# Both expert tables in one gather, and the value rows summed on VectorE

## The chip, the cores and the metric

The kernel runs on one core of a Trainium2 chip. The time is device microseconds of one execution of the whole program, as the median of three runs. The program is one inference step of a decoder layer: 1024 prompt tokens and 8 sample tokens. Only its last stage, the experts, is changed.

## The reference, cut to what matters

For each token the router has chosen, for each of 8 heads, 16 experts `e` and their gates. An expert is one row of `u` and one row of `v`, each of 1024 fp32 numbers (4 KB). There are 16384 experts.

```python
def one_block(args):
    hb, eb, gb = args                      # tokens x 1024, tokens x 8 x 16, tokens x 8 x 16
    a = jax.nn.gelu(jnp.einsum('td,thkd->thk', hb, u[eb]))
    return jnp.einsum('thk,thkd->td', gb * a, v[eb])
```

The result is multiplied by a gain, added to the residual, and normalised once more (`final_g`) to give `y`.

## The kernel before, in words

`program` runs its stages one behind the other: modulation, norm and projection, the prompt's and the sample's mixers, `merge_and_route`, and then `experts`. Between two stages stands a barrier of all engines. `experts` first does the 8 sample tokens (128 chosen rows each, tokens' experts on the partitions) and then the prompt.

The prompt's work is 8 tiles of 128 tokens (a token on each partition, loop `i`) by 8 heads (loop `h`), 64 heads in all. A head has 16 slots `n`. For a slot, one indirect DMA that GpSimd issues (POOL in the profile, L1534) gathers 128 rows, one for each token, into a buffer of 128 x 1024: into `U[n]` from `peer_u`, into `V[n]` from `peer_v`. A head so takes 16 gathers of U and then 16 gathers of V, each of 512 KB. The 16 slots fall into 4 groups of `GRP` = 4, with one semaphore for each group: `ul` and `vl` tell that a group has landed, `dotted` and `vdone` that a slot may be written again. GpSimd waits for these before each group (L1532).

VectorE (DVE) takes the dot product of each `U[n]` with `h2` (L1663: a multiply with a running sum, which the profile shows as a custom instruction and a short read of the accumulator). After the 16 dots of a head it computes the gelu and the weights `w` on 128 x 16 numbers: four small steps in `gelu_steps` (L1439 to L1442), an exponential on ScalarE (ACT, L1596), and four more small steps (L1670 to L1675). The helper `chained` makes each small step wait for the one ahead of it.

ScalarE then turns each column of `w` into a diagonal matrix `dg` (L1601), and TensorE (PE) multiplies it with `V[n]` and adds the products of all 128 slots of a tile in PSUM (L1577, `acc`). `tail(i)` of the tile's residual and norm runs on VectorE and ScalarE (L1683 to L1691, L1605, L1607) after the first head of the next tile, and ScalarE's queue stores `y` (L1609). SyncE loads `h2` and `x1` of the next tile as soon as `dots_done` and `x2` allow it.

Of the kernel before, what the change touches and what calls it, by code (L numbers as in the profile page):

```python
# [9 lines left out]
BF16 = mybir.dt.bfloat16  # L10
# [4 lines left out]
P = 128  # L15
D = 1024
# [3 lines left out]
NS = 8  # L20
# [1424 lines left out]
def experts(k, misc):  # L1445
# [7 lines left out]
             "staged", "dotted", "g_steps", "g_u", "g_exp", "w", "diag", "vdone", "zero", "tail_t", "t_steps", "y_out", "h2s", "nsel", "tiles_done")  # L1453
    s = {n: k.sem("ex_" + n) for n in names}
    us = [k.sem(f"ex_u_sample{n}") for n in range(NS)]
    vs = [k.sem(f"ex_v_sample{n}") for n in range(NS)]
    ul = [k.sem(f"ex_u_loaded{q}") for q in range(NQ)]
    vl = [k.sem(f"ex_v_loaded{q}") for q in range(NQ)]
    u_dram, v_dram = k.i["peer_u"], k.i["peer_v"]
    with k.phase() as f:  # L1460
        U = [f.sb(f"ex_U{n}", [P, D]) for n in range(NSLOT)]
        V = [f.sb(f"ex_V{n}", [P, D]) for n in range(NSLOT)]
# [22 lines left out]
        with nc.Block() as block:  # L1485
# [27 lines left out]
            @block.gpsimd  # L1513
            def _(pool):

                pool.wait_ge(s["idxT"], 1)
                for n in range(NS):
                    pool.indirect_dma_start(out=U[HALF + n][:, :], out_offset=None, in_=u_dram, in_offset=bass.IndirectOffsetOnAxis(ap=idxT[:, n:n + 1], axis=0)).then_inc(us[n], 16)  # L1518
                    pool.indirect_dma_start(out=V[HALF + n][:, :], out_offset=None, in_=v_dram, in_offset=bass.IndirectOffsetOnAxis(ap=idxT[:, n:n + 1], axis=0)).then_inc(vs[n], 16)


                def head(i, pair, b):

                    h = pair * 2 + b
                    nc.gpsimd.tensor_copy(idx[b][:, :], k.idx[:, bass.ds(i * P + h * NSLOT, NSLOT)]).then_inc(p["staged"], 1)  # L1525
                    pool.wait_ge(p["staged"], i * PH + h + 1)
                    for table, buf, used, loaded in ((u_dram, U, "dotted", ul), (v_dram, V, "vdone", vl)):
                        for n in range(NSLOT):
                            if n % GRP == 0:


                                pool.wait_ge(p[used], (i * PH + h) * NSLOT + n + GRP)  # L1532
                                pool.sem_inc(p["zero"], 1)  # L1533
                            pool.indirect_dma_start(out=buf[n][:, :], out_offset=None, in_=table,  # L1534
                                                    in_offset=bass.IndirectOffsetOnAxis(ap=idx[b][:, n:n + 1], axis=0)).then_inc(loaded[n // GRP], 16)

                with pool.Fori(0, TILES) as i:
                    with pool.Fori(0, PH // 2) as pair:  # L1538
                        for b in range(2):
                            head(i, pair, b)  # L1540

            @block.tensor
            def _(pe):

                pe.sem_inc(p["vdone"], HALF)
# [10 lines left out]
                for n in range(NS):  # L1556
                    pe.wait_ge(vs[n], 16)
# [7 lines left out]
                pe.sem_inc(p["vdone"], NSLOT - HALF)  # L1565
                pe.wait_ge(s["tiles_done"], 2)
                with pe.Fori(0, TILES) as i:
                    pe.wait_ge(p["acc_t"], i + 1)
                    for b in range(2):
                        nc.tensor.matmul(acc[:, b, :], zb[:, :], zr[:, :], start=True, stop=False)  # L1570
                    with pe.Fori(0, PH) as h:
                        for n in range(NSLOT):
                            if n % GRP == 0:
                                pe.wait_ge(vl[n // GRP], (i * PH + h) * (16 * GRP) + 16 * GRP)
                            pe.wait_ge(p["diag"], (i * PH + h) * NSLOT + n + 1)
                            for b in range(2):
                                last = nc.tensor.matmul(acc[:, b, :], dg[:, n, :], V[n][:, b * 512:(b + 1) * 512], start=False, stop=False)  # L1577
                            last.then_inc(p["vdone"], 1)
                    for b in range(2):
                        last = nc.tensor.matmul(acc[:, b, :], zb[:, :], zr[:, :], start=False, stop=True)  # L1580
                    last.then_inc(p["summed"], 1)

            @block.scalar
            def _(act):
# [37 lines left out]
            def _(dve):  # L1622

                dve.sem_inc(p["dotted"], HALF)
                nc.vector.memset(zb[:, :], 0.0).then_inc(s["tiles_done"], 1)
                nc.vector.memset(zr[:, :], 0.0).then_inc(s["tiles_done"], 1)
# [30 lines left out]
                dve.sem_inc(p["acc_t"], 1)  # L1657

                def head(i, h):
                    for n in range(NSLOT):  # L1660
                        if n % GRP == 0:
                            dve.wait_ge(ul[n // GRP], (i * PH + h) * (16 * GRP) + 16 * GRP)
                        nc.vector.tensor_tensor_reduce(out=U[n][:, :], in0=U[n][:, :], in1=h2[:, :], scale=1.0, scalar=0.0, op0=ALU.mult, op1=ALU.add,  # L1663
                                                       accum_out=a[:, n:n + 1]).then_inc(p["dotted"], 1)
                    dve.wait_ge(p["dotted"], (i * PH + h) * NSLOT + 2 * NSLOT)
                    dve.sem_inc(p["dots_done"], NSLOT)
                    link = chained(dve, p["g_steps"], (i * PH + h) * 6)
                    gelu_steps(nc, link, a[:, :], t[:, :], uu[:, :]).then_inc(p["g_u"], 1)
                    dve.wait_ge(p["g_exp"], i * PH + h + 1)
                    link(nc.vector.tensor_scalar_add(uu[:, :], uu[:, :], 1.0))  # L1670
                    link(nc.vector.reciprocal(t[:, :], uu[:, :]))
                    link(nc.vector.tensor_tensor(t[:, :], t[:, :], a[:, :], ALU.mult))
                    gate = k.gate[:, bass.ds(i * P + h * NSLOT, NSLOT)]
                    at_least(dve, p["diag"], (i * PH + h) * NSLOT)
                    nc.vector.tensor_tensor(w[:, :], t[:, :], gate, ALU.mult).then_inc(p["w"], 1)  # L1675

                def tail(i):
                    dve.wait_ge(p["summed"], i + 1)
# [4 lines left out]
                    nc.vector.tensor_tensor(y[:, :], accf, g2m[:, 0, :], ALU.mult).then_inc(p["acc_t"], 1)  # L1683
                    dve.wait_ge(p["acc_t"], i + 2)
# [77 lines left out]
```

## Time and profile before

| | |
|---|---|
| median of 3 runs (lowest, highest) | 6311.56 us (6309.52, 6317.09) |
| span of the profiled execution | 6308.8 us |
| PE busy | 4576.8 us (73%) |
| VectorE busy | 2487.9 us (39%) |
| ScalarE busy | 897.6 us (14%) |
| GpSimd busy | 2370.1 us (38%) |
| read from HBM | 1341.66 MB |

The profiled execution has no time of its own besides its span; the median of the runs is 2.8 us above the span, for what lies around the first and the last instruction. Busy shares are means over stages with different limits. The experts' stage begins near 3240 us and lasts to the end, so it is a little under half of the span.

### The profile page before, as it was taken

How to read it: one execution, taken by the hardware profiler on the slowest of the kernel's cores; microseconds unless marked ns; L12 is line 12 of the kernel's file. 1: busy time of each engine (PE TensorE's matmuls, PEld its weight loads, DVE VectorE, ACT ScalarE, POOL GpSimd, SP SyncE). 2: the span in 40 equal slices, each digit the busy share in tenths (PEclk: the TensorE clock that was granted, in tenths of full speed). 3: DMA queues.
4: the chain of work that ended last, by engine and by line, in shares of the span. 5: the costliest groups of instructions: out<-in, count | busy, mean ns of one | idle time of the engine just before them, and what ended most of it. 6: DMA issues, size and time to landing. Idle time of an engine off the chain costs nothing. (4 is left out here: it accounts for less than half of the span.)

```text
span 6308.8 us, 40559 instructions
## 1 busy us (share of the span) xinstructions
PE 4576.8 (73%) x11996; PEld 2161.0 (34%) x12036; DVE 2487.9 (39%) x5373; ACT 897.6 (14%) x1904; POOL 2370.1 (38%) x2136
## 2 busy tenths in 40 slices
PE   6999999976777767877746657656666566566666
PEld 2444444434444443433212222222222222222222
DVE  2000000004443344799974443443544444444434
ACT  1000000012222210111101011111111111111111
POOL 0000000000000000000037777777777777777776
PEclk8999999987767777988868878878878888788788
DMA  6144434641010033111049999999999999999998
GB/s 238 49 143 142 139 121 142 211 177 50 28 45 37 33 137 147 54 43 39 9 154 338 357 361 366 366 351 368 365 359 369 354 368 366 352 369 356 363 365 302
DMA packets 395337, 1409.24 MB, mean 223 GB/s; under 512 B 39803, under 2 KB 91683, under 8 KB 390500
## 3 DMA queue, kind: packets, MB, share of 16 engines
q0 software_dynamic: 297504, 1083.18, 45.8%
q1 hardware_dynamic: 72118, 272.53, 12.3%
q10 hardware_dynamic: 25664, 52.88, 2.2%
q8 instruction: 29, 0.48, 0.0%
q14 instruction: 22, 0.18, 0.0%
HBM read 1341.66 MB, written 159.08 MB: 238 GB/s over the span
## 5 line engine op out<-in xcount | busy, mean ns | idle before, releaser
L1577 PE MATMUL ex_acc<-ex_V,ex_diag 128*128 128x512 f32 x4096 | 1916.5, 631 | 960.3 <-ACT ex_diag L1601 882.1
L1663 DVE CUSTOM_DVE_ANT_0 ex_U<-ex_U,ex_h 128x1024 f32<-128x1024 f32 x1024 | 1195.5, 1223 | 1560.5 <-DMA ex_U<-in_peer_u,ex_idx 1438.7
L1577 PEld LDWEIGHTS ex_acc<-ex_V,ex_diag 128*128 128x128 f32 x4096 | 827.8, 204 | 2047.1 <-issue 1094.3
L1534 POOL DMA_INDIRECT ex_U<-in_peer_u,ex_idx x1024 | 1178.4, 1151 | 362.3 <-issue 334.8
L1534 POOL DMA_INDIRECT ex_V<-in_peer_v,ex_idx x1024 | 1150.6, 1124 | 312.1 <-issue 308.1
L390 PE MATMUL z_ps<-win,hT 128*128 128x464 f32 x3024 | 1188.0, 554 | 14.6 <-ACT z_stage L372 9.5
L390 PEld LDWEIGHTS z_ps<-win,hT 128*128 128x128 f32 x3024 | 538.9, 179 | 663.0 <-issue 648.5
L1518 POOL DMA_INDIRECT ex_U<-in_peer_u,ex_idxT x8 | 7.6, 949 | 1868.0 <-DVE ex_idxT L1631 1865.9
L466 POOL DMA_DIRECT2D mx_masks<-table_masks x1 | 0.7, 706 | 1362.3 <-POOLq L139 1362.3
L720 DVE TENSOR_SCALAR mx_xb<-mx_O,mx_ab 128x128 f32<-128x128 f32 x32 | 9.0, 344 | 1233.1 <-PE mx_O L533 1233.1
L1596 ACT ACTIVATE ex_u<-ex_u 128x16 f32<-128x16 f32 x64 | 13.8, 216 | 2478.6 <-DVE ex_u L1442 2082.7
L1601 ACT ACTIVATE ex_diag<-misc,ex_w 128x128 f32<-128x128 f32 x1024 | 305.9, 387 | 76.6 <-DVE ex_w L1675 70.7
L372 ACT COPY z_stage<-z_ps 128x464 f32<-128x464 f32 x189 | 102.8, 545 | 1100.1 <-PE z_ps L390 1076.4
L1199 PE MATMUL rt_G<-rt_wO,rt_Tg 128*128 128x512 f32 (+1 forms) x288 | 145.8, 670 | 9.2 <-ACT rt_Tg L1251 9.2
L593 PE MATMUL mx_big<-mx_kT,mx_qT 128*128 128x512 f32 x128 | 91.1, 804 | 77.1 <-DVE mx_kT L741 75.5
L1199 PE MATMUL rt_G<-rt_wQ,rt_Tg 128*128 128x512 f32 (+1 forms) x288 | 128.6, 605 | 9.1 <-ACT rt_Tg L1251 9.1
L798 DVE TENSOR_REDUCE mx_max<-mx_big 128x1 f32<-128x1920 f32 x32 | 69.0, 2158 | 165.4 <-PE mx_big L600 165.4
L1199 PE MATMUL rt_G<-rt_wA,rt_Tm 128*128 128x512 f32 (+1 forms) x288 | 128.1, 604 | 7.9 <-DMA rt_wA<-in_w_branch_a 7.9
L1388 DVE RECIPROCAL rt_gz<-rt_gz 128x2048 f32<-128x2048 f32 (+1 forms) x9 | 116.5, 12946 | 30.4 <-ACT rt_gz L1257 30.4
L614 PE MATMUL mx_T<-misc,mx_P 128*128 128x128 f32 x480 | 69.7, 290 | 62.2 <-DVE mx_PT L811 55.6
L631 PE MATMUL mx_O<-mx_V,mx_PT 128*128 128x128 f32 (+1 forms) x480 | 84.0, 355 | 11.2 <-DVE mx_PT L811 6.7
L1199 PEld LDWEIGHTS rt_G<-rt_wO,rt_Tg 128*128 128x128 f32 (+1 forms) x288 | 57.7, 204 | 92.9 <-issue 80.6
(333 smaller groups left out, 3429.2 us busy)
## 6 DMA issues: line engine op xcount, KB each, us to landing
out_kv_w_sample<-in_cache_kv_w SPq DMA_DIRECT2D x8, 8188.0 KB, 41.6
win<-in_w_in SPq DMA_DIRECT2D x21, 1856.0 KB, 10.1
z_scratch<-z_stage ACTq DMA_DIRECT2D x21, 1856.0 KB
ada<-in_ada_w SPq DMA_DIRECT2D x12, 2048.0 KB, 7.8
ex_U<-in_peer_u,ex_idx POOLq DMA_INDIRECT x1024
ex_V<-in_peer_v,ex_idx POOLq DMA_INDIRECT x1024
out_kv_w_sample<-in_cache_kv_w SPq DMA_DIRECT2D x8, 2044.0 KB, 17.1
mx_zg<-z_scratch SPq DMA_DIRECT2D x8, 1544.0 KB, 7.2
```

The lines of the kernel that those rows point to most:

```text
L372: nc.scalar.copy(zst[u][0:R, t, :], pz[t % NBK][0:R, 0:W]).then_inc(evac, 1)
L390: last = nc.tensor.matmul(pz[t % NBK][0:R, 0:W], hT[:, c, t * P:t * P + R], w[u][:, c, :], start=(c == 0), stop=(c == KD - 1))
L593: nc.tensor.matmul(big[:, b, :], qT[:, 8 + h, :], kT[:, 8 + h, b * 512:(b + 1) * 512], start=False, stop=True)
L614: last = nc.tensor.transpose(Tb[b % 2][:, (j % 4) * P:(j % 4 + 1) * P], Pm[:, j * P:(j + 1) * P], ident)
L631: last = nc.tensor.matmul(OM[h % 2][:, 0:HD], PT[h % 2][:, j, :], vv, start=(j == 0), stop=(j == KT - 1))
L798: nc.vector.reduce_max(mx[:, h:h + 1], sc_all[:, 0:NKEY], AX.X).then_inc(s["max_steps"], 1)
L1199: last = nc.tensor.matmul(G[0:R, bank + b, :], T[:, off + c, 0:R], w[:, c, b * 512:(b + 1) * 512], start=(c == 0), stop=(c == n - 1))
L1388: step(nc.vector.reciprocal(gz[0:R, :], gz[0:R, :]))
L1534: pool.indirect_dma_start(out=buf[n][:, :], out_offset=None, in_=table, in_offset=bass.IndirectOffsetOnAxis(ap=idx[b][:, n:n + 1], axis=0) ...
L1577: last = nc.tensor.matmul(acc[:, b, :], dg[:, n, :], V[n][:, b * 512:(b + 1) * 512], start=False, stop=False)
L1601: nc.scalar.activation(dg[:, n, :], ident, ACT.Copy, scale=w[:, n:n + 1]).then_inc(p["diag"], 1)
L1663: nc.vector.tensor_tensor_reduce(out=U[n][:, :], in0=U[n][:, :], in1=h2[:, :], scale=1.0, scalar=0.0, op0=ALU.mult, op1=ALU.add, accum_out ...
```

## The change

The host lays `peer_u` and `peer_v` side by side as one table `peer_uv` of 16384 rows of 8 KB. A gather brings 128 rows of 8 KB into one buffer `UV[n]` of 128 x 2048, of which `U[n]` and `V[n]` are the two halves. There are 16 gathers in a head in place of 32 (and 8 for the sample tokens in place of 16), and a slot is free again only when its V half has been used (`vdone`).

On VectorE, dots, gelu and weights go group by group: 4 dots, the eight small steps on 128 x 4, and then 4 multiply-adds `sums = V[n] * w[:, n] + sums` (L1659 of the changed kernel), each of which waits for the one ahead of it through `vdone`. The first slot of a tile is a plain multiplication (L1656). The diagonal matrices on ScalarE and the products on TensorE are gone; ScalarE's exponential comes 4 times in a head. `tail(i)` now stands behind the last head of its own tile, on VectorE and on ScalarE.

```diff
-        U = [f.sb(f"ex_U{n}", [P, D]) for n in range(NSLOT)]
-        V = [f.sb(f"ex_V{n}", [P, D]) for n in range(NSLOT)]
+        UV = [f.sb(f"ex_UV{n}", [P, 2 * D]) for n in range(NSLOT)]
+        U, V = [r[:, 0:D] for r in UV], [r[:, D:2 * D] for r in UV]
...
+                    for n in range(NSLOT):
+                        if n % GRP == 0:
+                            if first:
+                                pool.wait_ge(s["sample_free"], n + GRP)
+                            else:
+                                pool.wait_ge(p["vdone"], (i * PH + h) * NSLOT + n + GRP - NSLOT)
+                            pool.sem_inc(p["zero"], 1)
+                        pool.indirect_dma_start(out=UV[n][:, :], out_offset=None, in_=uv_dram,
+                                                in_offset=bass.IndirectOffsetOnAxis(ap=idx[b][:, n:n + 1], axis=0)).then_inc(uvl[n // GRP], 16)
...
-                            for b in range(2):
-                                last = nc.tensor.matmul(acc[:, b, :], dg[:, n, :], V[n][:, b * 512:(b + 1) * 512], start=False, stop=False)
-                            last.then_inc(p["vdone"], 1)
...
-                        act.wait_ge(p["vdone"], (i * PH + h) * NSLOT + n + 1)
-                        nc.scalar.activation(dg[:, n, :], ident, ACT.Copy, scale=w[:, n:n + 1]).then_inc(p["diag"], 1)
...
+                    for q in range(NQ):
+                        quad = slice(q * GRP, (q + 1) * GRP)
+                        dve.wait_ge(uvl[q], (i * PH + h) * (16 * GRP) + 16 * GRP)
+                        for n in range(q * GRP, (q + 1) * GRP):
+                            nc.vector.tensor_tensor_reduce(out=U[n], in0=U[n], in1=h2[:, :], scale=1.0, scalar=0.0, op0=ALU.mult, op1=ALU.add,
+                                                           accum_out=a[:, n:n + 1]).then_inc(p["dotted"], 1)
+                        dve.wait_ge(p["dotted"], (i * PH + h) * NSLOT + (q + 1) * GRP)
...
+                        gelu_steps(nc, link, a[:, quad], t[:, quad], uu[:, quad]).then_inc(p["g_u"], 1)
...
+                        nc.vector.tensor_tensor(w[:, quad], t[:, quad], gate, ALU.mult).then_inc(p["w"], 1)
+                        dve.wait_ge(p["w"], (i * PH + h) * NQ + q + 1)
+                        for n in range(q * GRP, (q + 1) * GRP):
+                            done = (i * PH + h) * NSLOT + n
+                            if first and n == 0:
+                                nc.vector.tensor_scalar(sums[:, :], V[n], w[:, n:n + 1], None, ALU.mult).then_inc(p["vdone"], 1)
+                            else:
+                                dve.wait_ge(p["vdone"], done)
+                                nc.vector.scalar_tensor_tensor(out=sums[:, :], in0=V[n], scalar=w[:, n:n + 1], in1=sums[:, :],
+                                                               op0=ALU.mult, op1=ALU.add).then_inc(p["vdone"], 1)
...
-                    if not (isinstance(i, int) and i == 0):
-                        tail(i - 1)
                     with dve.Fori(1, PH) as h:
                         head(i, h)
+                    tail(i)
```

VectorE, before, the end of one head inside the loop over heads (the last accumulator read of 16 dots is just ahead of these rows; ISA and REGISTER_ALU rows work out what a wait compares with):

```order
L1671 RECIPROCAL ex_t<-ex_u 128x16
L78 REGISTER_ALU
L1672 TENSOR_TENSOR ex_t<-ex_t,ex_a 128x16
L78 REGISTER_ALU
L1675 ISA
L1675 TENSOR_TENSOR ex_w<-ex_t,expert_gate 128x16
L1698 REGISTER_ALU
L1698 COMPARE_AND_BRANCH
```

VectorE, with the change, the end of one group of four slots at the same place of the loop:

```order
L1651 ISA
L1651 TENSOR_TENSOR ex_w<-ex_t,expert_gate 128x4
L1659 SCALAR_TENSOR_TENSOR ex_sums<-ex_UV,ex_w,ex_sums 128x1024
L1658 REGISTER_ALU
L1659 SCALAR_TENSOR_TENSOR ex_sums<-ex_UV,ex_w,ex_sums 128x1024
L1658 REGISTER_ALU
L1659 SCALAR_TENSOR_TENSOR ex_sums<-ex_UV,ex_w,ex_sums 128x1024
L1658 REGISTER_ALU
L1659 SCALAR_TENSOR_TENSOR ex_sums<-ex_UV,ex_w,ex_sums 128x1024
L1639 ISA ex_UV,ex_a<-ex_UV,ex_h 128x1024
L1639 ISA ex_a 128x1
```

Four multiply-adds have come in behind the weights, and the dots of the next group (L1639) stand behind them in the same queue; the head's 16 slots go through this four times.

GpSimd, before, one head inside its loop (copy of the head's indices, then its gathers):

```order
L1525 COPY ex_idx<-expert_idx 128x16
L1526 ISA
L1532 ISA
L1534 DMA ex_U<-in_peer_u,ex_idx 128x1024 x4
L1532 REGISTER_ALU
L1534 DMA ex_U<-in_peer_u,ex_idx 128x1024 x4
L1532 REGISTER_ALU
L1534 DMA ex_U<-in_peer_u,ex_idx 128x1024 x4
L1532 REGISTER_ALU
L1534 DMA ex_U<-in_peer_u,ex_idx 128x1024 x4
L1534 DMA ex_V<-in_peer_v,ex_idx 128x1024 x16
```

GpSimd, with the change, the same piece:

```order
L1522 COPY ex_idx<-expert_idx 128x16
L1523 ISA
L1529 ISA
L1531 DMA ex_UV<-in_peer_uv,ex_idx 128x2048 x4
L1529 REGISTER_ALU
L1531 DMA ex_UV<-in_peer_uv,ex_idx 128x2048 x4
L1529 REGISTER_ALU
L1531 DMA ex_UV<-in_peer_uv,ex_idx 128x2048 x8
```

The head has 16 gathers of twice the width where it had 32, and the wait of each group is now for the multiply-adds of the same group one head earlier.

## Rows read from the trace of the kernel before

**Rows 1.** The page's costliest groups, experts' stage: busy us, mean ns | idle before.
```profile
L1663 DVE CUSTOM_DVE_ANT_0 ex_U<-ex_U,ex_h 128x1024 f32<-128x1024 f32 x1024 | 1195.5, 1223 | 1560.5 <-DMA ex_U<-in_peer_u,ex_idx 1438.7
...
L1534 POOL DMA_INDIRECT ex_U<-in_peer_u,ex_idx x1024 | 1178.4, 1151 | 362.3 <-issue 334.8
L1534 POOL DMA_INDIRECT ex_V<-in_peer_v,ex_idx x1024 | 1150.6, 1124 | 312.1 <-issue 308.1
```

**Rows 2.** Timeline of GpSimd: start us, us, instruction [idle before].
```profile
4508.37 0.94 POOL L1534 DMA_INDIRECT ex_U<-in_peer_u,ex_idx  x1 [0.30 <-issue]
...
4512.10 1.97 POOL L1534 DMA_INDIRECT ex_U<-in_peer_u,ex_idx  x1 [0.30 <-issue]
4514.38 0.94 POOL L1534 DMA_INDIRECT ex_U<-in_peer_u,ex_idx  x1 [0.30 <-issue]
```

**Rows 3.** Stretches: us, PE, PEld, DVE, ACT, POOL busy, PEclk, DMA share, GB/s.
```profile
3260.00:3270.00 10.00, 10.00 (x13) 3.91 (x12) 3.69 (x6) 0.00 (x0) 7.26 (x9) 0.50 1.03 410
3310.00:3320.00 10.00, 0.00 (x0) 0.00 (x0) 9.68 (x20) 0.04 (x1) 9.79 (x1) 0.50 0.00 0
3350.00:3360.00 10.00, 1.54 (x4) 0.38 (x2) 7.80 (x15) 0.00 (x0) 8.17 (x7) 0.84 0.90 303
4000.00:5000.00 1000.00, 631.73 (x1352) 272.85 (x1356) 448.82 (x880) 135.56 (x387) 776.85 (x703) 0.81 0.97 362
```

**Rows 4.** Timeline of VectorE, last four dots of a head and its weights.
```profile
4526.17 1.23 DVE L1663 CUSTOM_DVE_ANT_0 ex_U<-ex_U,ex_h 128x1024 f32<-128x1024 f32 x1 [1.56 <-DMA ex_U<-in_peer_u,ex_idx]
...
4529.61 1.22 DVE L1663 CUSTOM_DVE_ANT_0 ex_U<-ex_U,ex_h 128x1024 f32<-128x1024 f32 x1
...
4531.00 0.18 DVE L1439 TENSOR_TENSOR ex_t<-ex_a 128x16 f32<-128x16 f32 x1 [0.15 <-DVE ex_a L1663]
...
4532.97 0.17 DVE L1675 TENSOR_TENSOR ex_w<-ex_t,expert_gate 128x16 f32<-128x16 f32 x1 [0.22 <-issue]
```

**Rows 5.** Timeline of VectorE, sample tokens, small steps of width 8.
```profile
3276.38 0.17 DVE L1439 TENSOR_TENSOR ex_t<-ex_a 128x8 f32<-128x8 f32 x1
...
3278.08 0.17 DVE L1644 TENSOR_TENSOR ex_t<-ex_t,ex_gT 128x8 f32<-128x8 f32 x1
```

**Rows 6.** Groups by line and shape on VectorE.
```profile
L1691 DVE SCALAR_TENSOR_TENSOR ex_y<-ex_y,ex_rs,ex_fg 128x1024 f32<-128x1024 f32 x8 | 10.3, 1285 | 9.9 <-ACT ex_rs L1607 6.2 <-issue 3.7
...
L1405 DVE SCALAR_TENSOR_TENSOR rt_mods<-rt_mods,rt_q 128x1024 f32<-128x1024 f32 x1 | 1.2, 1216 | 0.0
...
L215 DVE TENSOR_SCALAR e<-e 9x1024 f32<-9x1024 f32 x1 | 0.7, 680 | 8.7 <-ACT e L209 8.7
```

**Rows 7.** Timeline of VectorE in the routing stage, two chained steps.
```profile
2991.64 1.28 DVE L1420 SCALAR_TENSOR_TENSOR rt_h<-rt_mg,rt_rs,rt_mods 128x1024 f32<-128x1024 f32 x1 [1.25 <-ACT rt_rs L1278]
2992.96 1.22 DVE L1421 TENSOR_TENSOR rt_h<-rt_h,rt_mods 128x1024 f32<-128x1024 f32 x1
```

**Rows 8.** Timeline of VectorE: last sample step, first dot, first dot of the last head.
```profile
3299.37 1.27 DVE L1654 SCALAR_TENSOR_TENSOR ex_y<-ex_y,ex_rs,ex_fg 8x1024 f32<-8x1024 f32 x1 [1.19 <-issue]
3300.57 1.21 DVE L1663 CUSTOM_DVE_ANT_0 ex_U<-ex_U,ex_h 128x1024 f32<-128x1024 f32 x1
...
6243.29 1.23 DVE L1663 CUSTOM_DVE_ANT_0 ex_U<-ex_U,ex_h 128x1024 f32<-128x1024 f32 x1 [22.27 <-DMA ex_U<-in_peer_u,ex_idx]
```

**Rows 9.** Timeline of VectorE and ScalarE's queue, the tail of the last tile.
```profile
6297.68 1.22 DVE L1683 TENSOR_TENSOR ex_y<-ex_acc,ex_g 128x1024 f32<-128x1024 f32 x1 [31.03 <-PE ex_acc L1580]
...
6302.97 1.28 DVE L1691 SCALAR_TENSOR_TENSOR ex_y<-ex_y,ex_rs,ex_fg 128x1024 f32<-128x1024 f32 x1 [1.23 <-ACT ex_rs L1607]
...
6304.28 0.35 ACTq L1609 DMA_DIRECT2D out_y_prompt<-ex_y  x1
```

**Rows 10.** Timeline of GpSimd, first head of the first tile.
```profile
3300.25 19.54 POOL L1534 DMA_INDIRECT ex_V<-in_peer_v,ex_idx  x1 [0.30 <-issue]
```

**Rows 11.** Timeline of ScalarE, and one piece of the chain that ended last.
```profile
4538.07 1.28 ACT L1596 ACT_TABLE_LOAD   x1
...
3240.68 6.25 DMA ex_h<-h_scratch
```

More of the change, by code:

```diff
@@ L1522, in head @@
                 def head(i, pair, b):
                     h = pair * 2 + b
+                    first = isinstance(i, int) and isinstance(pair, int) and b == 0
                     nc.gpsimd.tensor_copy(idx[b][:, :], k.idx[:, bass.ds(i * P + h * NSLOT, NSLOT)]).then_inc(p["staged"], 1)
                     pool.wait_ge(p["staged"], i * PH + h + 1)
[L1527 to L1535, printed above, removed]
@@ L1539, in _, with tile @@
+                def tile(i):
+                    if isinstance(i, int):
+                        head(i, 0, 0)
+                        head(i, 0, 1)
+                    with pool.Fori(1 if isinstance(i, int) else 0, PH // 2) as pair:
                         for b in range(2):
                             head(i, pair, b)
+                first_then_loop(pool, TILES, tile)
             @block.tensor
             def _(pe):
-                pe.sem_inc(p["vdone"], HALF)
+                pe.sem_inc(s["sample_free"], HALF)
@@ L1564, in _ @@
                 pe.wait_ge(s["s_sum"], 1)
[L1565 to L1568, printed above, removed]
-                    for b in range(2):
[L1570 to L1576, printed above, removed]
-                                last = nc.tensor.matmul(acc[:, b, :], dg[:, n, :], V[n][:, b * 512:(b + 1) * 512], start=False, stop=False)
-                            last.then_inc(p["vdone"], 1)
-                    for b in range(2):
-                        last = nc.tensor.matmul(acc[:, b, :], zb[:, :], zr[:, :], start=False, stop=True)
-                    last.then_inc(p["summed"], 1)
+                pe.sem_inc(s["sample_free"], NSLOT - HALF)
             @block.scalar
@@ L1611, in tile @@
                 def tile(i):
-                    head(i, 0)
-                    if not (isinstance(i, int) and i == 0):
-                        tail(i - 1)
-                    with act.Fori(1, PH) as h:
+                    with act.Fori(0, PH) as h:
                         head(i, h)
+                    tail(i)
                 first_then_loop(act, TILES, tile)
-                tail(TILES - 1)
                 act.wait_ge(p["y_out"], 16 * TILES)
@@ L1677, in tail @@
                 def tail(i):
-                    dve.wait_ge(p["summed"], i + 1)
+                    dve.wait_ge(p["vdone"], (i + 1) * (PH * NSLOT))
                     dve.wait_ge(p["x1_l"], 16 * i + 16)
@@ L1695, in tile @@
                     head(i, 0)
-                    if not (isinstance(i, int) and i == 0):
-                        tail(i - 1)
                     with dve.Fori(1, PH) as h:
                         head(i, h)
+                    tail(i)
                 first_then_loop(dve, TILES, tile)
-                tail(TILES - 1)
 def program(nc, ins, outs):
```

72 lines of the change are left out of this document (28 added, 44 removed).

## The prediction

> **What bounds the kernel now.** I read the page's costliest groups first, then the timelines of GpSimd and VectorE side by side, then the stretches with their DMA rate. Only the experts' stage is touched, so only its limit counts. VectorE's 1024 dots are busy for 1196 us there and stand idle ahead of them for 1561 us, nearly all of it until a U buffer lands [rows 1]: VectorE waits for data. GpSimd is the opposite. Its 2048 gathers are busy for 1178 + 1151 us with 362 + 312 us between them, and that idle time is almost all "issue" [rows 1], 0.30 us after each gather [rows 2]: it waits for nobody and issues without a break. The sum, 3003 us, is the stage. The first dots of the first and of the last head lie 2942.7 us and 63 heads apart [rows 8]: 46.7 us a head.
>
> The DMA share of 0.97 at 362 GB/s [rows 3] looks like a full DMA, but in a stretch where GpSimd issues at its own pace the same queues move 410 GB/s [rows 3]. So the DMA is fed by GpSimd's pace and is not itself the limit. A head's 16.8 MB take 40.9 us at 410 GB/s, less than the 46.7 us.
>
> Why a head takes 46.7 us: a gather alone takes 0.94 + 0.30 = 1.24 us [rows 2], 32 of them 39.7 us. Gathers that are issued beside a dot take up to 1.97 us [rows 2], since such a gather gets on only when VectorE comes to an instruction's end; the means of 1151 and 1124 ns [rows 1] hold them: (1137 - 940) ns x 32 = 6.3 us. The 0.7 us that is left goes to the copy of the head's indices.
>
> **The change part by part.**
>
> *GpSimd and DMA.* 16 gathers a head at 1.24 us (free) to 2.27 us (beside VectorE) are 20 to 36 us, where 46.7 were needed. Whether a row of 8 KB costs GpSimd more than one of 4 KB no row shows: from nothing to twice the 0.94 us, which is 2.2 us each and 35 us a head, so even then not the limit below. The bytes are the same. GpSimd stops being the limit; what is late next is VectorE.
>
> *VectorE, one group of 4 slots*, by its rows:
> - 4 dots: the fourth starts 3.44 us after the first, and the first small step 1.39 us after that [rows 4]: 4.83 us.
> - Eight small steps with the exponential between them: 4531.00 to 4533.14 is 2.14 us for 128 x 16 in the loop [rows 4], 1.87 us for 128 x 8 in straight code [rows 5]. At 128 x 4 in the loop I take 2.0, with 1.8 and 2.14 as ends. Before, this was paid once a head and lay inside VectorE's wait for data; now it is paid four times and nothing hides it: the multiply-adds need `w`, and the next dots stand behind them in the queue.
> - Wait for `w` ahead of the first multiply-add: 0.06 us, from the step of 0.03 to 0.04 between chained instructions up to the 0.22 that L1675 shows [rows 4].
> - 4 multiply-adds. The same form (two SBUF tensors and a scalar for each partition) takes 1.285 us at L1691; with an immediate scalar it takes 1.216 [rows 6]. A step that waits for this form starts 1.32 us after it [rows 7]. The fourth is followed by a dot without a wait: there the step is 0.07 us shorter than the duration (3299.37 + 1.27 against 3300.57) [rows 8], so 1.21. Together 3 x 1.32 + 1.21 = 5.17 us.
>
> Sum: 4.83 + 2.0 + 0.06 + 5.17 = 12.06 us a group, 48.2 us a head. That is above the 46.7 us which GpSimd sets now, above the 40.9 of the DMA and above GpSimd's 20 to 36. Over 256 groups: 3087 us. The REGISTER_ALU rows between multiply-adds run while the one ahead is busy, as those between the small steps do, whose gaps are 0.04 us.
>
> The Trainium skill ("VectorE: DVE Perf Modes", The TRN2 errata) gives an fp32 two-tensor instruction (N + 151) / 0.96 ns, an estimate of 1.224 us at 1024 elements. The dots of 1.22 us agree, the scalar form of 1.285 us does not. By that formula the 1024 multiply-adds would cost 62 us less and the time would be 6387 us; I go by the row.
>
> *The first slot of a tile* is a plain multiplication, 0.68 us [rows 6] in place of 1.285: 8 x 0.6 = 5 us less.
>
> *Tails.* Before, a tail ran behind the next tile's first head, inside VectorE's wait for data. Now all dots of the next tile are queued behind it. From its first to its last instruction the last tile's tail takes 6.57 us (6297.68 to 6304.25) [rows 9]; less the overlap with the next dot 6.5 us, 8 times: 52 us.
>
> *Start.* The first dot starts at 3300.57, behind the sample tokens [rows 8]. Their chain through TensorE is not changed; their last U rows now come with their V rows, at 410 GB/s about 1 MB or 2 us later. I take 3302.6.
>
> *End.* From the end of the last VectorE instruction, 6304.25, to the end of the span, 6308.8: 4.5 us [rows 9].
>
> *Costed at nothing.* TensorE's products and ScalarE's diagonals: both off the path, and gone. The reload of `h2`: it starts when a tile's last dots are done and has 2 + 5.2 + 6.5 = 13.7 us of VectorE work to hide in; such a load took 6.25 us [rows 11]; without the cover it would be 8 x 6. ScalarE's table load, 1.28 us [rows 11], stands behind the previous exponential and is done long before the next group's; if it waited with the exponential it would cost 64 x 1.28 = 82 us at most. The 15 us in which a freed group must be issued and landed (4 x 2.27, then some 6 for a landing, as that load) has three other groups, 36 us, as cover.
>
> *Sum.* 3302.6 + 3087 - 5 + 52 + 4.5 = 6441 us. A dot that lets a gather in takes 1.23 and not 1.21 us; for multiply-adds I add 5 us. Span 6446, and 2.8 us around it as before: **6449 us, 2.2% slower**.
>
> **The rivals.**
>
> *A. VectorE is the bound, as above.* For it: every duration is a row, and the waits are chained. Ends: small steps 1.83 and no extra wait give 11.84 us a group, -56 us; small steps of 2.14 and gaps of 0.10 between multiply-adds give +97 us: 6393 to 6546. Chance 0.84.
>
> *B. VectorE is still the bound but goes through a group faster than GpSimd's old pace: faster than before.* Its place is the multiply-add. If four of them ran at the dots' step of 1.15 us, the group would lose 0.57 us (-147 us), and with small steps at 1.83 another 44: 6258 us. It decides from 11.54 us a group, which is a mean multiply-add step of 1.16. For it: the dots do run at 1.15. Against: each multiply-add waits for the one ahead, and the per-partition scalar form is 1.285 in every row. Chance 0.04, and 0.02 for landing within 0.2%, which is about what a measurement of this kernel can tell from no change.
>
> *C. GpSimd is starved by VectorE.* At 3300.25 one gather took 19.54 us, from the step ahead of 16 dots without a break until they were over [rows 10], and the DMA fell to 0 GB/s [rows 3]. With the change VectorE hardly ever stands still. If gathers got in only beside the small steps, two would fit in each group's 2 us, and two more would be issued with VectorE dry: 2 x 1.24 = 2.5 us a group, 638 us, about 7090 us. It decides when fewer than four gathers get in per 12.06 us. Against: beside the dots of all other heads a gather waits for one dot only (1.97 us [rows 2]; the mean over all is 1.14), and multiply-adds leave a gap. Chance 0.05. The Trainium skill ("GPSIMD Engine Reference", Key points) says that GpSimd shares its SBUF interfaces with VectorE and contends with instructions that have two SBUF inputs. By that rule, the trace agrees: 0.94 us alone, 1.97 beside a dot.
>
> *D. Rows of 8 KB move more slowly.* The DMA decides below 4.19 MB / 12.06 us = 348 GB/s. At the 303 GB/s of a stretch in which GpSimd is held up [rows 3], 13.8 us a group, it would be 445 us more, about 6890 us. Against: 410 GB/s with shorter rows [rows 3]. Chance 0.05.
>
> **How the numbers follow.** The time is A's, 6449 us. A's own ends with nearly all of its 0.84 reach from 6393 to 6546; I take 6393 to 6550, which leaves B, C, D and a little of A outside, 2 in 10. Faster by over 0.2%: B, 0.04. Within 0.2%: 0.02. Slower: A, C and D, 0.94.
>
> **What would show it.** Right: VectorE busy nearly throughout from 3300 us, a group's first dots 12.1 us apart, the multiply-adds' mean near 1285 ns with gaps of 0.04 us, small steps of 2.0 us four times a head, GpSimd waiting for `vdone` ahead of each group, DMA near 345 GB/s, 6.5 us between the tiles. Wrong: dots that wait for `uvl` (C if GpSimd's gathers are long at that place, D if they are short), a multiply-add step under 1.2 us (B), or gaps of 0.2 us ahead of each one, which would be 160 us beyond A.

## The result and the profile after

The changed kernel takes 6457.61 us (median of 4 runs, 6457.24 to 6460.05) against 6310.54 us for the kernel before on the same chip: ratio 1.0233, 95% interval 1.0219 to 1.0248. That is 147 us slower. The profiled execution took 6460.05 us with a span of 6458.2 us. Forecast were 6449 us and a span of 6446.

The costliest groups of the experts' stage, from the page of the changed kernel (busy us, mean ns of one | idle before):

```profile
L1531 POOL DMA_INDIRECT ex_UV<-in_peer_uv,ex_idx x1024 | 1276.6, 1247 | 1855.2 <-DVE ex_sums L1659 1569.4
L1659 DVE SCALAR_TENSOR_TENSOR ex_sums<-ex_UV,ex_w,ex_sums 128x1024 f32<-128x1024 f32 x1016 | 1305.5, 1285 | 36.3
L1639 DVE CUSTOM_DVE_ANT_0 ex_UV<-ex_UV,ex_h 128x1024 f32<-128x1024 f32 x1024 | 1193.1, 1220 | 27.4 <-issue 27.4
```

Read beside [rows 1]: who waits for whom has turned round. The dots stood idle for 1560.5 us until data came; now they stand idle for 27.4 us, and none of it is put down to a load. GpSimd, which issued without a break, now waits 1569.4 us for VectorE's multiply-adds to free a buffer. Its gathers are half as many.

The stretches (columns as in [rows 3]):

```profile
3310.00:3320.00 10.00, 0.00 (x0) 0.00 (x0) 9.35 (x19) 0.20 (x1) 7.01 (x6) 0.50 1.02 426
4000.00:5000.00 1000.00, 0.00 (x0) 0.00 (x0) 912.20 (x1630) 50.20 (x113) 407.02 (x342) 0.50 0.88 344
```

VectorE is busy for 912 of 1000 us where it was 449 [rows 3]. In 10 us in which it was fed freely the DMA moved 426 GB/s with the 8 KB rows; over the long stretch it is asked for 344. The granted clock of 0.50 costs nothing, since TensorE does nothing here.

One group of four slots, VectorE's timeline, from the small steps of one group to those of the next:

```profile
4501.50 0.16 DVE L1439 TENSOR_TENSOR ex_t<-ex_a 128x4 f32<-128x4 f32 x1
...
4503.42 0.16 DVE L1651 TENSOR_TENSOR ex_w<-ex_t,expert_gate 128x4 f32<-128x4 f32 x1
4503.62 5.25 DVE L1659 SCALAR_TENSOR_TENSOR ex_sums<-ex_UV,ex_w,ex_sums 128x1024 f32<-128x1024 f32 x4
4508.78 1.22 DVE L1639 CUSTOM_DVE_ANT_0 ex_UV<-ex_UV,ex_h 128x1024 f32<-128x1024 f32 x1
...
4513.55 0.16 DVE L1439 TENSOR_TENSOR ex_t<-ex_a 128x4 f32<-128x4 f32 x1
```

Nothing here waits for data: 2.12 us of small steps up to the first multiply-add, 5.16 us of multiply-adds, 4.77 us of dots, 12.05 us in all. The median over the 255 spacings is 11.98 us, since four dots take 4.70 us in the median. The two steps from a tile to the next that differ, first from tile 0 to tile 1 and then from tile 1 to tile 2:

```profile
3694.74 1.28 DVE L1676 SCALAR_TENSOR_TENSOR ex_y<-ex_y,ex_rs,ex_fg 128x1024 f32<-128x1024 f32 x1 [1.24 <-ACT ex_rs L1589]
3695.94 1.22 DVE L1639 CUSTOM_DVE_ANT_0 ex_UV<-ex_UV,ex_h 128x1024 f32<-128x1024 f32 x1
...
4084.77 1.28 DVE L1676 SCALAR_TENSOR_TENSOR ex_y<-ex_y,ex_rs,ex_fg 128x1024 f32<-128x1024 f32 x1 [1.23 <-ACT ex_rs L1589]
4090.59 1.23 DVE L1639 CUSTOM_DVE_ANT_0 ex_UV<-ex_UV,ex_h 128x1024 f32<-128x1024 f32 x1 [4.53 <-issue]
```

The second one has 4.53 us in which VectorE waits for nothing that the profile shows; six of the seven steps have it, 27.4 us together.

### The profile page after: what moved, and what is told of

It reads as the page before. It is cut to its first block, busy times and chain, and to the rows that moved or that the text cites. A ratio compares the mean times of both kernels' runs of the same rounds, so it can differ in the third digit from the quotient of the medians.

```text
span 6458.2 us, 33289 instructions
## 1 busy us (share of the span) xinstructions
PE 2658.9 (41%) x7884; PEld 1334.3 (21%) x7908; DVE 4053.0 (63%) x7931; ACT 648.9 (10%) x1086; POOL 1315.8 (20%) x1104
## 4 chain that ended last, share of the span: by engine, by line
DVE 41%; issue 7%; ACT 1%; PE 1%; DVEq 0%; DMA 0%; SPq 0%; ACTq 0%
DVE ex_UV L1639 18%; DVE ex_sums L1659 16%; DVE ex_u L1442 1%; DVE ex_u L1647 1%; ACT ex_u L1583 1%; DVE ex_t L1648 1%; DVE ex_t L1440 1%; DVE ex_u L1441 1%; DVE ex_t L1439 1%; DVE ex_t L1649 1%; DVE ex_w L1651 1%; PE ex_bc L1554 0%; DVEq L1651 0%; PE ex_acc L1561 0%; DVE ex_a L1639 0%
## 5 line engine op out<-in xcount | busy, mean ns | idle before, releaser
L1531 POOL DMA_INDIRECT ex_UV<-in_peer_uv,ex_idx x1024 | 1276.6, 1247 | 1855.2 <-DVE ex_sums L1659 1569.4
L1659 DVE SCALAR_TENSOR_TENSOR ex_sums<-ex_UV,ex_w,ex_sums 128x1024 f32<-128x1024 f32 x1016 | 1305.5, 1285 | 36.3
L1639 DVE CUSTOM_DVE_ANT_0 ex_UV<-ex_UV,ex_h 128x1024 f32<-128x1024 f32 x1024 | 1193.1, 1220 | 27.4 <-issue 27.4
L1583 ACT ACTIVATE ex_u<-ex_u 128x4 f32<-128x4 f32 x256 | 52.6, 205 | 2889.8 <-DVE ex_u L1442 2889.8
L1647 DVE TENSOR_SCALAR ex_u<-ex_u 128x4 f32<-128x4 f32 x256 | 57.8, 226 | 69.4 <-ACT ex_u L1583 69.4
L631 PEld LDWEIGHTS mx_O<-mx_V,mx_PT 128*128 128x128 f32 x480 | 83.2, 274 | 16.0 <-issue 12.5
L1583 ACT ACT_TABLE_LOAD x64 | 82.1, 1283 | 30.0 <-issue 27.2
L241 PE MATMUL mod_ps<-ada,cT 128*9 128x512 f32 x192 | 84.8, 605 | 0.4 <-DVE cT L219 0.4
## 6 DMA issues: line engine op xcount, KB each, us to landing
mx_zq<-z_scratch SPq DMA_DIRECT2D x8, 1536.0 KB, 10.2
```

The lines of the kernel that those rows point to most:

```text
L241: last = nc.tensor.matmul(pm[u][:, :], cT[:, c, :], w[u][:, c, :], start=(c == 0), stop=(c == KD - 1))
L631: last = nc.tensor.matmul(OM[h % 2][:, 0:HD], PT[h % 2][:, j, :], vv, start=(j == 0), stop=(j == KT - 1))
L1531: pool.indirect_dma_start(out=UV[n][:, :], out_offset=None, in_=uv_dram, in_offset=bass.IndirectOffsetOnAxis(ap=idx[b][:, n:n + 1], axis=0 ...
L1583: nc.scalar.activation(uu[:, quad], uu[:, quad], ACT.Exp, scale=-2 * GELU_C).then_inc(p["g_exp"], 1)
L1639: nc.vector.tensor_tensor_reduce(out=U[n], in0=U[n], in1=h2[:, :], scale=1.0, scalar=0.0, op0=ALU.mult, op1=ALU.add, accum_out=a[:, n:n + ...
L1647: link(nc.vector.tensor_scalar_add(uu[:, quad], uu[:, quad], 1.0))
```

## The experiments

Theory: VectorE has become the limit because multiply-adds and small steps stand in its queue; the merged gather by itself is a gain. Its rivals: the loads (8 KB rows, or GpSimd) still decide, or decide as well. All times are medians of 4 runs, each beside runs of the kernel before on the same chip; those had medians from 6306.52 to 6318.17 us, so times of different rows compare to about 10 us, and the intervals are the safer guide.

| kernel | us | ratio to before, 95% interval |
|---|---|---|
| the change | 6457.61 | 1.0219 to 1.0248 |
| merged gather, sum on TensorE | 5889.42 | 0.9307 to 0.9338 |
| multiply-adds, two gathers a slot | 6640.42 | 1.0489 to 1.0524 |
| the change, 8 slots a pass of small steps | 6159.58 | 0.9734 to 0.9767 |
| the change, two accumulators | 6391.03 | 1.0098 to 1.0131 |
| the change, h2 loaded once | 6449.88 | 1.0218 to 1.0253 |
| the change, VectorE's tiles in line | 6422.21 | 1.0164 to 1.0203 |
| before, h2 in PSUM | 5956.75 | 0.9431 to 0.9466 |
| multiply-adds, two gathers, h2 in PSUM | 6450.22 | 1.0213 to 1.0247 |
| merged gather, sum on TensorE, h2 in PSUM | 5897.15 | 0.9330 to 0.9361 |

### One part alone: the merged gather

The four passes of small steps a head stay as in the change; only the sum goes back to TensorE.

```diff
 act: nc.scalar.activation(uu[:, quad], uu[:, quad], ACT.Exp, ...)
+     act.wait_ge(p["w"], (i * PH + h) * NQ + q + 1)
+     for n in range(q * GRP, (q + 1) * GRP):
+         act.wait_ge(p["vdone"], (i * PH + h) * NSLOT + n + 1)
+         nc.scalar.activation(dg[:, n, :], ident, ACT.Copy, scale=w[:, n:n + 1]).then_inc(p["diag"], 1)
...
 dve:
-     nc.vector.scalar_tensor_tensor(out=sums[:, :], in0=V[n], scalar=w[:, n:n + 1], in1=sums[:, :], ...)
...
 pe:
+     last = nc.tensor.matmul(acc[:, b, :], dg[:, n, :], V[n][:, b * 512:(b + 1) * 512], start=False, stop=False)
```

> One part of the change alone: 8 KB rows of both tables in one gather and small steps four times a head, as changed, but the value rows are summed on TensorE with ScalarE's diagonals, as before. Theory (the multiply-adds made VectorE the limit; the merged gather by itself relieves GpSimd): VectorE needs 4 x (4.73 + 2.06 + 0.2) = 28 us a head, GpSimd 16 gathers of at most 1.55 us = 25 us, TensorE 32 products in some 28 us, so the DMA decides, at the 410 to 426 GB/s that it reached in the stretches where it was fed freely: 39.4 to 40.9 us a head, 2520 to 2620 us for 64 heads, and with a start at 3307 and some 15 us at the end 5840 to 5950 us. Rival 1 (8 KB rows do no better than the 344 to 362 GB/s of the long stretches): 46.4 to 48.8 us a head, 6290 to 6450 us. Rival 2 (a buffer held until the TensorE sum is through comes free too late): the dots wait for loads while the DMA stands below 380 GB/s, over 6150 us.

Measured: 5889.42 us, 0.9323 of before. The stretch and VectorE's dots, by line from 3300 us on:

```profile
4000.00:5000.00 1000.00, 768.28 (x1602) 317.56 (x1603) 611.82 (x1603) 188.20 (x537) 427.62 (x424) 0.92 1.01 422
```
```profile
L1654 DVE CUSTOM_DVE_ANT_0 ex_UV<-ex_UV,ex_h 128x1024 f32<-128x1024 f32 x1024 | 1193.9, 1222 | 740.7 <-DMA ex_UV<-in_peer_uv,ex_idx 740.7
L1528 POOL DMA_INDIRECT ex_UV<-in_peer_uv,ex_idx x1015 | 1030.5, 1015 | 1451.5 <-PE ex_acc L1571 1200.4 <-issue 250.2 <-POOL ex_idx L1522 0.9
```

The DMA runs at 422 GB/s with a share of 1.01, VectorE waits for loads and GpSimd for free buffers: this kernel is at the DMA's limit, 39.8 us a head in the median. The Trainium skill ("HBM Reference", Specifications (TRN2)) says that a core that streams alone measures about 425 GB/s; the trace agrees with 422. So the merge is worth 429 us (6318.17 us for the kernel before on this chip) when the sum stays where it was, and 8 KB rows are no slower.

### The other part alone: the multiply-adds

```diff
- pool.indirect_dma_start(out=UV[n][:, :], out_offset=None, in_=uv_dram, ...)
+ pool.indirect_dma_start(out=U[n], out_offset=None, in_=u_dram, ...)
+ pool.indirect_dma_start(out=V[n], out_offset=None, in_=v_dram, ...)
...
```

> The other part alone: multiply-adds on VectorE as changed, but each slot's U and V row fetched by two gathers of 4 KB from two tables. Theory (with multiply-adds VectorE hardly stands still, and GpSimd's gathers beside it take 1.25 us in the mean with 0.30 us between them, whatever their rows): 32 x 1.55 = 49.5 us a head against VectorE's 47.9, so 6458 plus 64 x 1.6 = 6560 us, 6470 at least, with dots that wait for loads. Rival (each gather waits for an instruction of VectorE, 1.97 + 0.30 us): 72.6 us a head, 3307 + 4650 = 7960 us. Second rival (gathers beside multiply-adds cost no more than alone, 1.24 us, 39.7 us a head): VectorE decides as before, 6458 us and no change.

Measured: 6640.42 us, slower than expected by 80 but with the mechanism that was expected: dots that wait for loads. The dots, by line:

```profile
L1642 DVE CUSTOM_DVE_ANT_0 ex_UV<-ex_UV,ex_h 128x1024 f32<-128x1024 f32 x1022 | 1192.4, 1222 | 210.9 <-DMA ex_UV<-in_peer_v,ex_idx 182.7 <-issue 28.1
```

The profiled spans lie 183 us apart; as the first dot here comes 10.2 us earlier (3297.23 us), the prompt takes 194 us longer, and 182.7 of them are these waits. GpSimd's timeline shows why its gathers cost more than 1.25 us:

```profile
4495.57 1.88 POOL L1532 DMA_INDIRECT ex_UV<-in_peer_u,ex_idx  x1 [0.30 <-issue]
4497.76 1.02 POOL L1534 DMA_INDIRECT ex_UV<-in_peer_v,ex_idx  x1 [0.30 <-issue]
4499.08 1.02 POOL L1532 DMA_INDIRECT ex_UV<-in_peer_u,ex_idx  x1 [0.30 <-issue]
4500.40 1.02 POOL L1534 DMA_INDIRECT ex_UV<-in_peer_v,ex_idx  x1 [0.30 <-issue]
4501.72 1.97 POOL L1532 DMA_INDIRECT ex_UV<-in_peer_u,ex_idx  x1 [0.30 <-issue]
4504.00 1.99 POOL L1534 DMA_INDIRECT ex_UV<-in_peer_v,ex_idx  x1 [0.30 <-issue]
```

VectorE's four multiply-adds lie from 4495.35 to 4500.5, its four dots from 4500.52 to 4505.2. Beside multiply-adds gathers start 1.32 us apart, the step of one multiply-add; beside dots 2.28 us apart, two dots. The means are 1267 and 1328 ns, so (1298 + 300) x 32 = 51.1 us a head, more than VectorE's 47.9; the heads' first dots lie 52.1 us apart. The expectation had taken the 1247 ns of the changed kernel, where half of the gathers take 0.94 us.

### Fewer passes of small steps

The condition stands ahead of the gathers' wait for free buffers, which counts by `FREE` too.

```diff
-    GRP = 4
+    GRP, FREE = 8, 4
...
-                        if n % GRP == 0:
+                        if n % FREE == 0:
...
```

> The changed kernel with 8 slots to a pass of small steps in place of 4, buffers still freed by fours. Theory (VectorE decides and every pass of small steps is on the path): two passes a head fall away, each 2.06 us of steps plus 0.11 to 0.24 us ahead of them: 2 x 2.2 x 64 = 280 us less, 6180 us (6160 to 6210), which would be faster than the kernel before. The DMA would need 385 GB/s, less than the 410 to 426 seen. Rival (the loads decide as well, at the 344 GB/s they run at now): no gain, 6458 us, and dots that wait for loads.

Measured: 6159.58 us, faster than before. The dots, by line:

```profile
L1639 DVE CUSTOM_DVE_ANT_0 ex_UV<-ex_UV,ex_h 128x1024 f32<-128x1024 f32 x1024 | 1183.0, 1219 | 5.0 <-DMA ex_UV<-in_peer_uv,ex_idx 5.0
```

From a group's first dot to the next group's it is 21.84 us in the median for 8 slots, where two groups of 4 take 23.96: 2.12 us a pass, and 271 us for the 128 passes that fell away. So the small steps, hidden before, are fully on the path. The two profiled spans, 6458.2 and 6157.9 us, lie 300.3 us apart. Of the rest, 3.5 us are an earlier first dot, and 27.4 us are the gaps at the tile ends: this kernel has none, as all idle time ahead of its dots is the 5.0 us until loads landed (at 381 GB/s). The expectation had the mechanism, with 2.2 us a pass a little too dear; that the gaps would go it did not foresee.

### A multiply-add that does not wait for the one ahead

```diff
+    part = sums2[n % 2]
...
-    dve.wait_ge(p["vdone"], done)
-    nc.vector.scalar_tensor_tensor(out=sums[:, :], in0=V[n], scalar=w[:, n:n + 1], in1=sums[:, :], ...)
+    dve.wait_ge(p["vdone"], done - 1)
+    nc.vector.scalar_tensor_tensor(out=part[:, :], in0=V[n], scalar=w[:, n:n + 1], in1=part[:, :], ...)
...
```

> The changed kernel with two accumulators that alternate, so that a multiply-add never waits for the one just ahead of it; the two are added once a tile. Theory (the wait for the one ahead is what makes the step 1.32 us): the step falls to 1.285 less the 0.07 us by which the next instruction starts early where nothing is waited for, 1.215; a group falls from 5.16 to 4.86 us, 77 us in all, less 8 x 1.2 us for the additions: 6390 us. Rival (the step is set by the instruction, whatever it waits for): 6458 plus 8 x 1.2 less 8 x 0.5 = 6464 us.

Measured: 6391.03 us. A group's multiply-adds on VectorE's timeline:

```profile
4521.50 4.87 DVE L1661 SCALAR_TENSOR_TENSOR ex_sums<-ex_UV,ex_w,ex_sums 128x1024 f32<-128x1024 f32 x4
4526.29 1.22 DVE L1640 CUSTOM_DVE_ANT_0 ex_UV<-ex_UV,ex_h 128x1024 f32<-128x1024 f32 x1
```

From the first multiply-add to the next dot it is 4.79 us where it was 5.16: the wait for the one just ahead costs 0.12 us at three places of four. It does not reach the dots' pace: (4.87 - 1.28) / 3 is 1.20 us, not 1.15. The small steps up to the first multiply-add take 2.21 us in the median here, where they took 2.12, so that a group falls by 0.28 us only, from 11.98 to 11.70; what makes them longer is not shown.

### The steps between tiles

```diff
 sp, h2 loaded once:
-    at_least(sp, p["dots_done"], last_dot)
-    sp.dma_start(h2[:, :], k.h2[bass.ds(rows, P), :]).then_inc(p["h2_l"], 16)
     if first:
+        sp.dma_start(h2[:, :], k.h2[bass.ds(rows, P), :]).then_inc(p["h2_l"], 16)
...
 dve, tiles in line:
-    first_then_loop(dve, TILES, tile)
+    for i in range(TILES):
+        tile(i)
```

> The changed kernel without the reload of h2: it is loaded for the first tile only and used for all eight, so the other tiles' dots are not those of the reference. It asks what the 4.5 us are by which the first dots of tiles 2 to 7 start late, 27.4 us in all, which the page of the changed kernel puts down to issue. Theory (they come from the branch back to the head of VectorE's outer loop, since the step from tile 0 to tile 1, which has a reload but no such branch, has no gap): the gaps stay, 6458 us. Rival (the reload of h2 is late): the gaps go, 6431 us.

> The changed kernel with VectorE's eight tiles written out one after the other in place of a first tile and a loop over seven; all other engines as changed. Theory (the branch back of the outer loop): the six gaps of 4.5 us ahead of a tile's first dot fall below 0.5 us, 6458 - 27 = 6431 us. Rival (the reload of h2, or whatever else comes between two tiles): the gaps stay, 6458 us. Second rival (code that has not run before starts as late as code behind a branch back): the gaps stay or grow, and come where the loop over heads begins too.

Measured: 6449.88 us without the reload, 6422.21 us in line. The dots by line, first without the reload and then in line:

```profile
L1638 DVE CUSTOM_DVE_ANT_0 ex_UV<-ex_UV,ex_h 128x1024 f32<-128x1024 f32 x1020 | 1187.2, 1219 | 26.6 <-issue 26.6
```
```profile
L1639 DVE CUSTOM_DVE_ANT_0 ex_UV<-ex_UV,ex_h 128x1024 f32<-128x1024 f32 x1024 | 1192.7, 1220 | 0.0
```

Without the reload the gaps are as they were; its profiled span is 16 us shorter only because its first dot starts at 3289.85 and not at 3307.42, after stages that were not touched. In line they are gone: 27.4 of the 38.5 us between the two profiled spans. Of the rest, 4.5 us are an earlier first dot (3302.96), and 5.9 us are tiles that take up to 1.3 us less besides the gap (389.15 us from tile 1's first dot to tile 2's, against 394.65 with a gap of 4.53). So the reload of `h2` does not make the gap, and without a branch back there is none.

The branch back alone is not enough, though. The kernel with 8 slots a pass and the one with the merged gather and the sum on TensorE branch back in the same way, and all idle time ahead of their dots is put down to loads of data (the lines above): no gap. Their loops' bodies are shorter. What goes with the gap is the queue of instruction loads, in which each packet brings 8 KB of code (its line on the pages of the change, of 8 slots a pass, and of the tiles in line: packets, MB, share):

```profile
q14 instruction: 56, 0.46, 0.0%
```
```profile
q14 instruction: 26, 0.21, 0.0%
```
```profile
q14 instruction: 36, 0.29, 0.0%
```

In the changed kernel five packets come with each of the six branches back, and one of them begins inside each gap, 2.1 to 2.2 us ahead of the tile's first dot (at 4088.41 us, where the dot starts at 4090.59). With 8 slots a pass none comes from 4020 us to the last tile, over five branches back, and with the sum on TensorE none from 3690 us on. In line the code is loaded too, but without a gap. So the gap stands with code that is loaded behind a branch back; no run changes that loading alone.

### What held the kernel before

The PSUM tile `bc[0]` of the sample tokens is free by then; the copy runs once a tile.

```diff
+    h2p = bc[0][:, :, :].rearrange("p b n -> p (b n)")
+    nc.vector.tensor_copy(h2p, h2[:, :]).then_inc(s["t_steps"], 1)
...
-    nc.vector.tensor_tensor_reduce(out=U[n][:, :], in0=U[n][:, :], in1=h2[:, :], ...)
+    nc.vector.tensor_tensor_reduce(out=U[n][:, :], in0=U[n][:, :], in1=h2p, ...)
```

> The kernel before, unchanged but that each tile's h2 is copied once into a PSUM tile and the dots read it from there in place of SBUF. It asks whether the kernel before was held by gathers that wait for VectorE's dots. Theory (a gather waits where a dot reads two SBUF tensors; beside the sample tokens' dots, which read one operand from PSUM, gathers take 0.94 us in the trace of before): the gathers' means fall from 1151 and 1124 to some 945 ns, a head from 46.7 to 39.7 + 0.7 = 40.4 us, or to the 39.8 to 40.9 us that the DMA needs at 410 to 422 GB/s; 64 x 5.8 to 6.3 = 370 to 400 us less, 5920 to 5950 us, and the DMA near 415 GB/s. Rival (the gathers are long because of something else, such as full queues): means above 1100 ns and 6310 us as before.

Measured: 5956.75 us, 0.9449 of before. The gathers by line, and the stretch:

```profile
L1534 POOL DMA_INDIRECT ex_V<-in_peer_v,ex_idx x1016 | 952.0, 937 | 346.7 <-issue 304.2 <-PE ex_acc L1577 42.5
L1534 POOL DMA_INDIRECT ex_U<-in_peer_u,ex_idx x1008 | 949.7, 942 | 351.6 <-issue 288.1 <-DVE ex_a L1665 34.7 <-POOL ex_idx L1525 23.3
```
```profile
4000.00:5000.00 1000.00, 723.23 (x1548) 312.54 (x1552) 506.24 (x987) 154.40 (x441) 732.36 (x799) 0.86 1.03 410
```

One operand of the dots moved to PSUM takes 350 us out of a kernel whose VectorE was busy for 39% of its span. The means of 1151 and 1124 ns [rows 1] fall to 942 and 937, and the DMA goes from 362 [rows 3] to 410 GB/s. The Trainium skill ("SBUF — State Buffer", Who interferes with whom) says that a VectorE instruction with two SBUF inputs contends with a GpSimd instruction that reads SBUF, and one with at most one SBUF input, outside the two-port modes, does not; the trace agrees, by these means.

> The kernel with multiply-adds and two 4 KB gathers a slot (6640 us), but with h2 copied once a tile into PSUM and the dots reading it there. Theory (its 52 us a head are GpSimd's, because gathers beside SBUF dots take up to 2 us; beside PSUM dots 0.94, beside multiply-adds 1.02): a gather's pitch falls to 1.24 to 1.32 us, 32 of them and the copy of the indices to 41 to 44 us, less than VectorE's 47.9, and VectorE decides again: 6458 us and 8 copies of 1.2 us, 6440 to 6475 us, with dots that wait for hardly any load. Rival (two gathers a slot are too many beside multiply-adds alone): the gathers' mean stays above 1200 ns and the time above 6550 us.

Measured: 6450.22 us; its interval of ratios overlaps that of the change. The gathers and the dots, by line:

```profile
L1534 POOL DMA_INDIRECT ex_UV<-in_peer_v,ex_idx x1012 | 1139.1, 1126 | 341.8 <-issue 341.8
L1532 POOL DMA_INDIRECT ex_UV<-in_peer_u,ex_idx x1011 | 983.7, 973 | 596.0 <-DVE ex_sums L1662 306.7 <-issue 239.9 <-POOL ex_idx L1523 49.5
L1642 DVE CUSTOM_DVE_ANT_0 ex_UV<-ex_UV,ex_bc 128x1024 f32<-128x1024 f32 x1020 | 1183.0, 1216 | 1.3 <-DVE ex_bc L1685 1.3
```

With `h2` in PSUM 32 gathers a head keep up (the dots wait for no load, GpSimd waits 306.7 us for multiply-adds), and VectorE decides as in the change. So beside multiply-adds the merge is worth some 180 us only as long as the dots hold GpSimd, and nothing that shows after that.

> The fastest kernel so far (8 KB rows in one gather, sum on TensorE, 5889 us) with its dots reading h2 from PSUM. Theory (it stands at the DMA's limit, 422 GB/s, and GpSimd waits for free buffers): gathers' mean from 1015 to some 945 ns, and no change of the time, 5880 to 5900 us. Rival (the long gathers beside dots still delay the loads): 64 x 16 x 0.07 = 70 us less, 5820 us.

Measured: 5897.15 us; its interval of ratios, 0.9330 to 0.9361, overlaps that of the kernel without PSUM. The gathers by line, and the stretch:

```profile
L1528 POOL DMA_INDIRECT ex_UV<-in_peer_uv,ex_idx x1015 | 958.3, 944 | 1578.4 <-PE ex_acc L1571 1329.5 <-issue 248.9
```
```profile
4000.00:5000.00 1000.00, 765.74 (x1596) 316.84 (x1596) 612.40 (x1601) 186.55 (x532) 379.34 (x419) 0.92 1.01 420
```

The gathers' mean is 944 ns, the DMA runs at 420 GB/s: freeing GpSimd at the DMA's limit gives nothing. The kernel with the merged gather, the sum on TensorE and `h2` in SBUF beats both kernels: 429 us less than the kernel before on its chip, and 568 less than the change.

## Why the prediction was right

The forecast was rival A's, and A is what the traces and runs show: VectorE decides, and the small steps, the multiply-adds and the tails in its queue make it slower than GpSimd was. That the span came within 12 us of the forecast is in part luck: two errors of 20 and 27 us nearly cancel.

| term | predicted | after |
|---|---|---|
| first dot | 3302.6 us | 3307.42 us |
| four dots to the first small step | 4.83 us | 4.70 us (median) |
| small steps to the first multiply-add | 2.06 us | 2.12 us (median) |
| four multiply-adds to the next dot | 5.17 us | 5.16 us (median) |
| a group, 256 times | 12.06 us | 11.98 us (median) |
| a tail | 6.5 us | 6.57 us (each) |
| between tiles besides the tail | 0 | 27.4 us in all |
| end | 4.5 us | 4.6 us |

- **Start.** The first dot is 6.9 us later than in [rows 8], 2 were forecast. The stage itself began later: its first gather is issued at 3245.43 us where it was 3241.16, after stages that were not touched. The 2 us for V rows that come with the last U rows are not shown: from the first gather to the first dot of the prompt it is 59.4 us before and 62.0 in the change, but 58.7 to 61.8 us in five other kernels with the same merged gathers for the sample tokens.
- **What bounded the kernel before.** Gathers that wait for dots were put at 6.3 us a head. Taking the waits away with the dots' operand in PSUM gave 350 us, 5.5 us a head. It stops at 41.1 us a head in the mean: the DMA needs 40.9 us at its 410 GB/s, and GpSimd's own pace, by the expectation above, allows 40.4, so which of the two stops it is not separated.
- **Multiply-adds.** 1285 ns in the mean, as the row of the tails said [rows 6]. The step of 1.32 us was the wait's, as two accumulators show. The 5 us that were added for multiply-adds that let a gather in do not show: all 1016 take 1283 to 1299 ns. The formula of the Trainium skill ("VectorE: DVE Perf Modes", The TRN2 errata), an estimate of 1.224 us, does not agree with the 1285 ns of this form.
- **Small steps.** Hidden before, paid 256 times now; 256 x 2.12 us is 543 us, more than three times the loss of 147; halving the passes gave 2.12 us back for each. With the merged gather, a sum in multiply-adds with two passes a head is faster than the kernel before.
- **Tails and tile ends.** The tail was right. That nothing else lies between two tiles was wrong: 4.5 us behind each branch back of VectorE's outer loop. The trace of before could not show it: VectorE stands idle for 23.6 us there ahead of the second tile's first dot, and the queue of instruction loads is empty from 3654 us to VectorE's last instruction. The prediction asked of the reload of `h2` what hides it, and did not ask it of the loop.
- **The group** was 0.08 us too dear, 20 us in all (dots 0.13 too dear, small steps 0.06 too cheap); this and the 27.4 us nearly cancel. The dots' 4.83 us held the 0.15 us ahead of the first small step of [rows 4], which only a head's fourth group shows in the change. 3307 + 256 x 11.98 - 4 + 8 x 6.5 + 27 + 5 = 6454, against 6458.2.
- **The loss**, 149 us between the two profiled spans, is nearly all accounted for: 77 us of heads (47.9 against 46.7 us, 64 times), 52 of tails, 27 of gaps and 7 of a later start, less 4 for the first slots and some 14 for an end that was longer before.
- **B** (multiply-adds at the dots' pace) fell: 1.32 us, and 1.20 even without the wait for the one just ahead. **D** (slower 8 KB rows) fell: 422 GB/s. **C** (GpSimd starved): in the change the four gathers of a group are through within some 6 us and GpSimd then waits for VectorE. With two gathers a slot, a milder form of C is what decides, at 52 us a head.

The two parts do not add up: the merge alone gives -429 us, the multiply-adds alone +322, both together +147 (all three with four passes of small steps a head). Each part moves the limit to another engine: DMA, GpSimd and VectorE in turn.

## What to carry to other kernels

An engine that is 39% busy can have room in the mean and none on the path: count what one pass of the loop puts in its queue, and above all the small chained steps that a wait for data used to cover. When GpSimd's gathers look slow, see what VectorE reads at that time before merging them: one operand in PSUM was worth 350 us here with no change to the gathers. And test the parts of a change by themselves: here the better half alone is 7% faster than before.

## What the runs showed of the hardware

- Gathers go in step with VectorE: 2.28 us apart beside dots of 1.15 us with two SBUF operands, 1.32 us apart beside chained multiply-adds, 1.24 us beside dots with one operand in PSUM. The copy of a head's 16 indices on GpSimd goes the same way: 976 ns in the mean in the trace of the kernel with the merged gather and the sum on TensorE, 275 ns once `h2` is in PSUM. In the first head a gather is held for all dots that follow each other: 19.54 us over 16 before [rows 10], 5.78 us over 4 in the change; why it is not so in later heads stays open.
- A wait on the instruction just ahead costs a 1024-element multiply-add 0.12 us; a wait on the one before that costs nothing that shows.
- The branch back of a long outer loop costs VectorE 4.5 us, that of a shorter one (8 slots a pass) nothing. The queue of instruction loads has 22 packets before, 56 in the change, 26 with 8 slots a pass; that the gap is the loading of code is argued from this and from the packet that begins in each gap, not shown by a run of its own.
- With GpSimd waiting for free buffers the DMA queues move 420 to 422 GB/s in rows of 8 KB. In rows of 4 KB they moved 410 GB/s at a share of 1.03, with GpSimd close to its own pace, so that 410 is their limit is not shown.
